# A 2 MB weight chunk loaded as two transfers of 1 MB, each half with its own signals

## The edit

Each chunk becomes two transfers of 1 MB: of every partition's 16 KB first the first 8 KB, then the last 8 KB. Each half has its own semaphore per place (`landed` and `landed_b`, again old ones, with `BEFORE_B`). TensorE waits for each half before the step that first uses it and raises `chunk_used` after each half; so `chunk_used` counts to 12 per expert, and all who wait for it wait for doubled numbers. SP waits for each half of a place and refills it by itself.

```diff
+BEFORE_B = (64, 128, 512, 512, 512, 512, 32, 64)
+        landed_b = [dec_here, st_here] + keys_here + [pr_here, x_here]
-            def chunk(e, k, n):
+            def chunk(e, k, n, used=None):
...
-                sp.dma_start(whole[slot], w).then_inc(landed[slot], 16)
+                for h in range(2):
+                    if used is not None:
+                        sp.wait_ge(chunk_used, used + h)
+                    sp.dma_start(whole[slot][:, 2048 * h:2048 * (h + 1)], w[:, 2048 * h:2048 * (h + 1)]).then_inc((landed, landed_b)[h][slot], 16)
...
             for n in range(SLOTS, 24):
-                sp.wait_ge(chunk_used, n - 7)
-                chunk(n // 6, n % 6, n)
+                chunk(n // 6, n % 6, n, 2 * n - 15)
...
-                slots_out(buf, half, n * 6 + 6)
+                slots_out(buf, half, n * 12 + 12)
...
-                    if k % 2 == 0:
-                        pe.wait_ge(landed[home], here)
+                    pe.wait_ge(landed[home] if k % 2 == 0 else landed_b[home], here[k % 2])
...
-                    if k % 2:
-                        done.then_inc(chunk_used, 1)
+                    done.then_inc(chunk_used, 1)
...
-                    if k % 4 == 0:
-                        pe.wait_ge(landed[home], here)
+                    if k % 2 == 0:
+                        pe.wait_ge(landed[home] if k % 4 == 0 else landed_b[home], here[k % 4 // 2])
...
-                    if k % 4 == 3:
+                    if k % 2:
                         done.then_inc(chunk_used, 1)
...
-                return slot, turns * 16 + (BEFORE[slot] + 16 * (m // SLOTS + 1))
+                return slot, [turns * 16 + (b + 16 * (m // SLOTS + 1)) for b in (BEFORE[slot], BEFORE_B[slot])]
```

More of the change, by code:

```diff
@@ L533, in _ @@
             for n in range(SLOTS, 24):
-                sp.wait_ge(chunk_used, n - 7)
-                chunk(n // 6, n % 6, n)
+                chunk(n // 6, n % 6, n, 2 * n - 15)
             with sp.Fori(1, NE // 4 - 1) as g:
                 for m in range(24):
-                    sp.wait_ge(chunk_used, g * 24 + (m - 7))
-                    chunk(g * 4 + m // 6, m % 6, m)
+                    chunk(g * 4 + m // 6, m % 6, m, g * 48 + (2 * m - 15))
             for n in range(6 * (NE - 4), 6 * (NE - 2)):
-                sp.wait_ge(chunk_used, n - 7)
-                chunk(n // 6, n % 6, n)
+                chunk(n // 6, n % 6, n, 2 * n - 15)
             for j, (s, k) in enumerate(LAST):
                 n = 6 * (NE - 2) + j
-                sp.wait_ge(chunk_used, n - 7)
-                chunk(NE - 2 + s, k, n)
+                chunk(NE - 2 + s, k, n, 2 * n - 15)
             def store_result(first):
@@ L562, in _ @@
                         for k in range(6):
-                            sp.wait_ge(chunk_used, i * 24 + (6 * NE + 6 * j + k - 7))
-                            chunk(e, k, 6 * j + k)
+                            chunk(e, k, 6 * j + k, i * 48 + (2 * (6 * NE + 6 * j + k) - 15))
                 store_result(3)
@@ L931, in last_pair @@
                     else:
-                        slots_out(buf, 0, n * 6 + 10)
+                        slots_out(buf, 0, n * 12 + 20)
                     act.wait_ge(at_tr, n + half + 1)
@@ L937, in last_pair @@
                 gather_out(p)
-                slots_out(buf, 1, n * 6 + 12)
+                slots_out(buf, 1, n * 12 + 24)
             def experts(count, base):
@@ L2311, in pick_bias @@
                 if not n_zero:
-                    dve.wait_ge(chunk_used, n * 6 - 2)
+                    dve.wait_ge(chunk_used, n * 12 - 4)
                 nc.vector.tensor_copy(ebuf, sel[:, bass.ds(i, 1)].broadcast_to([P, CAP])).then_inc(ebuf_done, 1)
@@ L2359, in expert @@
                     pick_gates(p, tab, gates, i - 1)
-                dve.wait_ge(chunk_used, n * 6 + (2 if s and together else 4))
+                dve.wait_ge(chunk_used, n * 12 + (4 if s and together else 8))
                 nc.vector.tensor_scalar(gb, bank(0), 7.0, None, ALU.min).then_inc(g_done, 1)
```

## What the kernel has to compute

```
logits = x @ w_router + b_router;  top 4 of 32, softmax over the 4
gu  = x[toks] @ w_gate_up[e] + b_gate_up[e]        # 1024 -> 2048
act = (clip(u) + 1) * (g * sigmoid(1.702 * g)),  g = min(gu[:, :1024], 7)
y   = act @ w_down[e] + b_down[e]                  # 1024 -> 1024
out = sum over the token's 4 experts of gate * y
```

## Baseline

| | |
|---|---|
| time, median of 3 runs | 1410.76 us (1408.98 to 1411.65) |
| profiled execution | 1410.03 us, span 1408.2 us |
| TensorE matmuls busy | 1366.3 us (97%) |
| VectorE, ScalarE, GpSimd busy | 502.9, 219.8, 69.5 us |
| bytes moved by DMA | 487.27 MB, 346 GB/s over the span |
| DMA packets | 62013 |
| expert weight chunks issued | 192 of 2048 KB |

### Profiler output for the unedited kernel

How to read it: one execution, slowest core, us unless ns; L and a number is a source line. 1 busy time by engine, 2 the same in 40 slices (tenths; PEclk the granted TensorE clock), 3 DMA queues, 4 the chain that set the end, 5 groups by cost and what they waited for, 6 DMA issues and landing times.

```text
span 1408.2 us, 17311 instructions
## 1 busy us (share of the span) xinstructions
PE 1366.3 (97%) x6624; PEld 557.3 (40%) x6624; DVE 502.9 (36%) x1075; ACT 219.8 (16%) x405; POOL 69.5 (5%) x64
## 2 busy tenths in 40 slices
PE   8999999999999999999999999999999999999996
PEld 3544555555456433333333333333333333333332
DVE  3135887853222432233222322332223222232234
ACT  2111232111011311011111110111111111111102
POOL 1103402220001000000000000000000000000000
PEclk9999999999999999999999999999999999999998
DMA  9524354396768699999999999999999999999993
GB/s 384 169 90 159 120 124 160 105 319 258 294 248 341 250 390 427 425 429 427 430 428 429 428 428 429 428 431 426 430 427 430 428 428 428 428 429 428 430 426 152
DMA packets 62013, 487.27 MB, mean 346 GB/s; under 512 B 8295, under 2 KB 30247, under 8 KB 33164
## 3 DMA queue, kind: packets, MB, share of 16 engines
q1 hardware_dynamic: 59660, 481.91, 83.2%
q0 software_dynamic: 1152, 4.19, 0.7%
q10 hardware_dynamic: 1152, 0.52, 0.1%
HBM read 482.49 MB, written 4.08 MB: 346 GB/s over the span
## 4 chain that ended last, share of the span: by engine, by line
PE 58%; DMA 14%; DVE 2%; issue 0%; ACT 0%; DVEq 0%; SPq 0%
PE ps L1697 24%; PE ps L1724 13%; DMA z<-in_w_gate_up 7%; DMA ring<-in_w_gate_up 7%; PE ps L1638 5%; PE ps L1669 3%; PE ps L1506 3%; PE ps L1683 2%; PE ps L1673 1%; PE ps L1012 1%; PE ps L1013 1%; PE ps L1646 1%; PE ps L1710 1%; PE ps L1654 1%; PE ps L1016 0%
## 5 line engine op out<-in xcount | busy, mean ns | idle before, releaser
L1697 PE MATMUL ps<-ring,z 128*64 128x512 f32 x1552 | 343.7, 594 | 9.7 <-DMA ring<-in_w_gate_up 9.1
L2361 DVE TENSOR_SCALAR actT<-ps 128x512 f32<-128x512 f32 x32 | 22.1, 692 | 589.0 <-PE ps L1697 589.0
L1697 PEld LDWEIGHTS ps<-ring,z 128*64 128x64 f32 x1552 | 108.5, 137 | 239.3 <-issue 217.6
L1724 PE MATMUL ps<-ring,z 128*64 128x512 f32 x752 | 167.7, 594 | 0.0
L1035 PE MATMUL ps<-ring,actT 128*128 128x512 f32 (+1 forms) x208 | 105.8, 590 | 0.1
L1036 PE MATMUL ps<-ring,actT 128*128 128x512 f32 (+1 forms) x208 | 103.8, 580 | 0.0
L1724 PEld LDWEIGHTS ps<-ring,z 128*64 128x64 f32 x752 | 52.5, 137 | 109.9 <-issue 109.1
L1638 PE MATMUL ps<-z,actT 128*64 128x512 f32 x384 | 89.1, 596 | 1.2 <-DVE actT L2300 1.2
L1669 PE MATMUL ps<-z,aT 128*128 128x512 f32 x128 | 66.2, 619 | 1.3 <-ACT z L898 1.3
L2329 DVE TENSOR_TENSOR xr<-xr,z 128x512 f32<-128x512 f32 (+1 forms) x80 | 63.8, 797 | 2.7
L2321 DVE TENSOR_TENSOR z<-ps,z 128x512 f32<-128x512 f32 x64 | 44.1, 689 | 51.1 <-PE ps L1669 51.1
(11 more groups left out here) (363 smaller groups left out, 1321.3 us busy)
## 6 DMA issues: line engine op xcount, KB each, us to landing
ring<-in_w_gate_up SPq DMA_DIRECT2D x97, 2048.0 KB, 26.6
ring<-in_w_down SPq DMA_DIRECT2D x47, 2048.0 KB, 29.1
z<-in_w_gate_up SPq DMA_DIRECT2D x16, 2048.0 KB, 27.1
more_w<-in_w_gate_up SPq DMA_DIRECT2D x15, 2048.0 KB, 25.9
ring<-in_w_ada SPq DMA_DIRECT2D x11, 2048.0 KB, 9.4
ring<-in_w_in SPq DMA_DIRECT2D x11, 2048.0 KB, 8.3
more_w<-in_w_down SPq DMA_DIRECT2D x9, 2048.0 KB, 30.1
z<-in_w_down SPq DMA_DIRECT2D x8, 2048.0 KB, 32.7
```

What stands on the lines that cost most here:

```text
L1697: done = nc.tensor.matmul(bank(q // 2)[64 * (q % 2):64 * (q % 2) + 64, :], lhs, homes[home][4 * (k % 2) + q], start=False, stop=k == 7)
L1724: done = nc.tensor.matmul(bank(2)[64 * q:64 * q + 64, :], lhs, homes[home][2 * (k % 4) + q], start=k == 0, stop=k == 7)
```

## Expected

The DMA engines, never pausing after the restart at 498.94 us, were taken as the bound. 1410.03 - 1.75 (earlier restart) - 1.9 (shorter tail) + 9.7 (more packets) = 1416.1 us; forecast 1416, range 1409 to 1423.

## Measured

Run time went up by 0.77%.

The changed kernel takes 1421.03 us (median of six runs, 1417.82 to 1422.07) against 1409.09 us for the kernel before (six runs on the same chip, 1407.64 to 1411.65): ratio 1.0077, 95% interval 1.0066 to 1.0089, so 11.9 us slower. The direction was forecast; the size was not, for the forecast was 1416 us. The profiled execution took 1420.4 us, its span 1418.6.

The account below looks back on a forecast made before the run.

Parts of the forecast that it names:

- The bound: Expert stage: DMA engines never pause after the restart at 498.94 us; 180 chunks at 4.894 us each take 881 us.
- Restart, -1.75 us: Hole early in the expert stage: half places let SP reissue weights 1.75 us earlier, gained once, not per chunk.
- Tail, -1.9 us: End of the expert stage: only half the last chunk's matmuls remain after its last half lands, saving 1.9 us.
- Work costed at nothing: Extra TensorE waits and increments, SP's doubled issues of 0.33 us and other engines' doubled counts: all covered, 0 us.
- Packets, +9.7 us: Expert-stage weight transfers: nine more packets per chunk on each engine, 6 ns each, over 180 chunks: 9.7 us slower.
- the one at 17.5 us: Trace row of 8 KB packets (half a w_in tile), loads queued around: 315.3 ns each, giving 10.7 ns per extra packet.
- the one at 335 us: Trace row of 8 KB branch-weight packets, little else running: 309.3 ns each, giving -1.3 ns per extra packet, taken as 0.
- Full price: Rival for the weight transfers: an extra packet costs over 8 ns; 1423.7 us at 10.7 ns; chance 0.18.
- The page's rule: Skill's fixed cost of about three cycles per packet: estimate 3.6 ns per extra packet, sum +2.1 us.
- half price: Rival for the weight transfers: an extra packet costs 2 to 4.5 ns; 1412.1 us at 3.6 ns; chance 0.17.
- nearly free: Rival for the weight transfers: an extra packet costs under 2 ns; 1406.4 to 1409.6 us; chance 0.15.
- doesn't do what it says: Rival at restart and tail: earlier release brings no earlier restart, tail stays bound; 3.65 us fall away, 1419.7 us; chance 0.05.

Follow-up runs that it names:

- whole places: Changed kernel's two 1 MB transfers per chunk kept, but SP waits for a whole place and TensorE for a whole chunk: 1426.51 us against 1408.88 for the kernel before, ratio 1.0110.

## Review

### Why the prediction was right in sign and wrong in size

- **The bound** was right: the engines are full from the restart to the end (share 1.01), and the time follows the flow. The sum for the kernel before, 881 us and 1 to the end at 1381, "as seen", was 3 us short: from the restart to the last weight load it is 885.16 us, with 1.8 lost at the restart and the last transfers still moving in 1382 to 1384. Most of that stands in both kernels and drops out of the difference.
- **Restart, -1.75 us:** measured -1.72 at SP, undone exactly by whole places. That it is "the one that counts" was too simple: some 0.6 us more are lost just behind it in the changed kernel, and where only the first chunks were split, the next stop, with 1.0 us of stock left, ran dry.
- **Tail, -1.9 us:** measured -1.79 by the weight load, and undone by whole places (4.97 us against 5.02 before). Some 1.0 us is lost again ahead of it, as one or two engines end later than the rest.
- **Work costed at nothing:** right. Early pairs take 56.29 us as before. SP's issues take far longer than the 0.33 us assumed (1.9), but leave no gap in the flow.
- **Packets, +9.7 us: the mechanism was right, this term of the sum was mis-sized.** The prediction took 6 ns for each of nine extra packets; it is 78 ns a chunk, 8.7 each, and 14.1 us. It is also not nine alike: the second transfer with its signal costs nothing that pairs show (58.73 us), and the eight data packets 9.4 ns each, whether 16 KB is cut to 8 or to 4. The rows had it: the one at 17.5 us was the stage's own (315.3 for 314.9 ns) and the one at 335 us (309.3) was not. The middle between them was a hedge, though the reason to prefer the former, the full queue, stood in the same sentence; that the full queue is what makes the two rows differ is not shown. Full price, "p over 8 ns" with a chance of 0.18, is what happened. Of the 5.75 us between the two sums of the account 4.4 are this term; the rest is nearly all the 1.2 at the restart and at the end, for which the prediction had no term.
- **The page's rule.** Pairs of 59.67 us against 58.73 say 8.7 ns for a packet. The Trainium skill ("DMA: Bandwidth & Descriptors", section "Why small descriptors are slow (HBM only)") has a fixed three cycles for it, by which the prediction's estimate was 3.6 ns and +2.1 us in all; here the measurement decides, at 2.4 times that.
- **The other rivals:** half price and nearly free are excluded by the pairs; "doesn't do what it says" by the restart and the tail.

### What to carry to other kernels

When a full transfer queue sets the time, count packets before anything else: here a finer transfer cost about 9 ns for every packet on every engine and all the way, and its earlier release paid only at the stops and at the end. So split the few chunks there, if any, and leave the body whole; here that was worth a tenth of a per cent. Read the price from the row whose queue is in the same state as the stage in question, and don't settle between two rows. And when a restart is moved earlier, look how much stock the next stop has left; it may be the next to run dry.

### What the runs showed of the hardware that was not expected

- A price of 9.4 ns for each further packet, by the pairs, the same from 16 to 8 and from 8 to 4 KB, and 8 ns from 32 to 16 KB with its signals. The recorded durations agree: 615.9, 314.9 and 164.2 ns (102.6% x 16 x 300 us / 30001) for 16, 8 and 4 KB, each overlapping the next by about 4. What in the chip takes this time is not shown.
- A transfer into 64 neighbouring partitions ran at half rate, 215 GB/s, and into every second partition at full rate, 428 GB/s.
- An issue can hold SP for long without loss to the flow: 1.9 us in the median in the changed kernel (0.33 before). It went with the packets that a chunk is cut into and not with its transfers: two transfers of 16 KB packets held SP for 0.48 us each, one of 8 KB packets for 2.5, one of 4 KB packets for 4.7 (gate chunks, median).
